# Gated recurrence of a hybrid decoder step: decays multiplied up over doubling blocks in place, instead of by logarithms, scans and exponentials

### What does this kernel compute?

```python
f = lb + (1.0 - lb) * jax.nn.sigmoid(fr)      # forget gates, per position, head and key
rk = 1.0 - f                                  # keys
rlogf = jnp.log(f)

def gla_chunk(S0, q, k, v, logf):
    b = jnp.cumsum(logf, axis=1)
    ...
    diff = b[:, :, None] - b[:, None, :]
    decay = jnp.exp(jnp.where(causal[None, :, :, None, None], diff, -jnp.inf))
    scores = jnp.einsum('bthk,bshk,btshk->bths', q, k, decay)
    o = jnp.einsum('bths,bshv->bthv', scores, v) + jnp.einsum('bthk,bhkv->bthv', q * jnp.exp(b), S0)
    b_last = b[:, -1]
    S = jnp.exp(b_last)[..., None] * S0 + jnp.einsum('bshk,bshv->bhkv', k * jnp.exp(b_last[:, None] - b), v)
    return o, S
```

### What does the change do?

The levels run the other way, from half size 1 up to 64, and the factors are products of forget gates. At level n each block of 2 x 2^n positions has, per head and key, the product of the gates of its first and second half (`decays_of`); `block_decays` multiplies neighbours to get the next level's. After the level's score matmuls have read queries and keys, `update` multiplies the queries of every second half by the first half's product, and the keys of every first half by the second half's, in place. After seven levels the queries hold the decay from the chunk's start and the keys the decay to its end, which the chunk steps use as they are. Logarithms, scans, differences, exponentials and the three tiles `X0`, `X1`, `X2` are gone. `level_queries` gives the queries their own position's gate after the diagonal. Levels lie in blocks 3, 4, 5, 7, 8, 9 and 10 (before: 4, 6, 7, 9, 10, 12, 13), chunk steps begin in block 11 (before: 14), the stage has 18 steps (before: 20), and the tail's products run in blocks 3 to 7. The sample states `s0` have a place of their own and are loaded when the input projection is done. The diff, cut:

```diff
-    HALVES = [64, 32, 16, 8, 4, 2, 1]
+    HALVES = [1, 2, 4, 8, 16, 32, 64]
+    DECAYS_AT = [0, 0, 264, 396, 462, 496, 512, 520]
...
-    STEPS = 20
+    STEPS = 18
...
-    PE_AHEAD = {1: [("diagonal", 0)], 2: [("diagonal", 1)], 4: [("level", 0, 0)], 6: [("level", 1, 0)],
-                7: [("level", 2, 0)], 9: [("level", 3, 0), ("level_tail", 3)], 10: [("level", 4, 0), ("level_tail", 4)],
-                12: [("level", 5, 0), ("level_tail", 5)], 13: [("level", 6, 0), ("level_tail", 6)]}
...
+    LEV_READY = 30
+    CHUNK0 = 11
+    LEVEL_IN = [3, 4, 5, 7, 8, 9, 10]
+    PE_AHEAD = {1: [("diagonal", 0)], 2: [("diagonal", 1)], **{b: [("level", n, 0)] for n, b in enumerate(LEVEL_IN)}}
+    PE_AMID = {2: [("v_turn", 3), ("v_turn", 4)], **{b: [("level", n, 1)] for n, b in enumerate(LEVEL_IN)},
+               **{CHUNK0 + c: [("decayed", c)] for c in range(5)}}
+    PE_BEHIND = {CHUNK0 + c: [("rec_out", c), ("state", c)] + ([("rank1", c)] if c < 3 else []) for c in range(5)}
...
+    ACT_BEHIND = {0: ["v_sample", "k_sample"], 2: [("v_turn", 3), ("v_turn", 4)],
+                  **{CHUNK0 + c: [("decayed", c)] for c in range(5)}, 17: ["att_hi"]}
+    DVE_AHEAD = {0: ["keys"], 1: [("block_decays", 1)], 2: [("block_decays", 3)], 3: [("block_decays", 5)],
+                 **{b + 1: [("scores", n, 1), ("update", n, 1)] for n, b in enumerate(LEVEL_IN)}}
+    for n in range(5):
+        PE_BEHIND[3 + n] = [("tail", n)]
+        DVE_AHEAD[4 + n] = DVE_AHEAD.get(4 + n, []) + [("tail", n)]
+    DVE_BEHIND = {0: [("block_decays", 0)], 1: [("diagonal", 0), ("queries", 0), ("block_decays", 2)],
+                  2: [("diagonal", 1), ("queries", 1), ("block_decays", 4)],
+                  **{b: [("scores", n, 0), ("update", n, 0)] for n, b in enumerate(LEVEL_IN)},
...
+                  17: ["att_lo"]}
...
-                def level(lev, hp):
+                def head_pair_products(ps, hp):
 
...
                     for m in range(8):
                         h, c = 2 * hp + m // 4, m % 4
                         mm = pe.matmul(ps[:, m * P:(m + 1) * P], K[:, h, c * P:(c + 1) * P], B[:, h, c * P:(c + 1) * P],
                                        start=True, stop=True)
...
+                def level(n, hp):
+
+                    ps = rec_begin(("level", n, hp))
+                    wait_level(pe, L, n, hp)
+                    rec_finish(head_pair_products(ps, hp), ("level", n, hp))
...
-                    if n == 22:
-                        for h in range(4):
-                            wait(act, "forget", L, 4, h + 1)
-                            act.activation(log_f[:, h, :], B[:, 4 + h, 0:TP], ACT.Ln).then_inc(S["log_forget"], 1)
...
-                def level_exp(lev, half):
-
-                    hs, w = HALVES[lev], (512 if HALVES[lev] >= 16 else TP)
-                    wait(act, "lev_diff", L, 14, 2 * lev + half + 1)
-                    at = X[lev % 3][:, :, 0:w].rearrange("p h (b c) -> p h b c", c=2 * hs)
-                    at = at[:, :, :, 0:hs] if half else at[:, :, :, hs:]
-                    act.activation(at, at, ACT.Exp).then_inc(S["lev_exp"], 1)
...
+                def block_decays(n):
+
+
+                    wait(vec, "forget", L, 4, 4)
+                    if n:
+                        wait(vec, "decays_ready", L, 8, n)
+                    pairs, size = decays_of(n), 2 << n
+                    count = (TP if size <= 16 else 512) // size
+                    dst = last_decay[:, :, 0:4] if n == 6 else block_decay[:, :, DECAYS_AT[n + 1]:DECAYS_AT[n + 1] + count]
+                    TT(dst, pairs[:, :, :, 0], pairs[:, :, :, 1], ALU.mult).then_inc(S["decays_ready"], 1)
...
+                def update(n, hs, at, r0, w, done):
+
+                    pairs = decays_of(n)[:, at, r0 // (2 * hs):(r0 + w) // (2 * hs)]
+                    qv, kv = (src[:, at, r0:r0 + w].rearrange("p h (b c) -> p h b c", c=2 * hs) for src in (B, K))
+                    heads = at.stop - at.start
+                    first, second = (pairs[:, :, :, e:e + 1].broadcast_to((P, heads, w // (2 * hs), hs)) for e in range(2))
+                    TT(qv[:, :, :, hs:], qv[:, :, :, hs:], first, ALU.mult).then_inc(S[done], 1)
+                    TT(kv[:, :, :, 0:hs], kv[:, :, :, 0:hs], second, ALU.mult).then_inc(S[done], 1)
+
+                def level_update(n, hp):
+
+                    if n:
+                        wait(vec, "decays_ready", L, 8, n)
+                    wait_level(vec, L, n, hp)
+                    update(n, HALVES[n], slice(2 * hp, 2 * hp + 2), 0, 512, "lev_ready")
...
-                def level_diff(lev, half):
-
-                    xv, bv, qv, kv, hs, w = level_views(lev)
-                    if lev == 0 and half == 0:
-                        wait(vec, "decay_sum", L, 20, 20)
-                    mid = bv[:, :, :, hs - 1:hs].broadcast_to((P, 4, w // (2 * hs), hs))
-                    if half == 0:
-                        TT(xv[:, :, :, hs:], bv[:, :, :, hs:], mid, ALU.subtract).then_inc(S["lev_diff"], 1)
-                    else:
-                        TT(xv[:, :, :, 0:hs], mid, bv[:, :, :, 0:hs], ALU.subtract).then_inc(S["lev_diff"], 1)
-
-                def level_product(lev, half):
-
-                    xv, bv, qv, kv, hs, w = level_views(lev)
-                    wait(vec, "lev_exp", L, 14, 2 * lev + half + 1)
-                    if half == 0:
-                        TT(xv[:, :, :, hs:], xv[:, :, :, hs:], qv[:, :, :, hs:], ALU.mult).then_inc(S["lev_ready"], 1)
-                    else:
-                        TT(xv[:, :, :, 0:hs], xv[:, :, :, 0:hs], kv[:, :, :, 0:hs], ALU.mult).then_inc(S["lev_ready"], 1)
```

More of the change, by code:

```diff
@@ L143, in build @@
     BLOCKS = 17
-    STEPS = 20
+    STEPS = 18
     rec = ["v_sample", "k_sample", ("diagonal", 0), ("diagonal", 1), ("v_turn", 3), ("v_turn", 4)]
-    rec += [("level", lev, hp) for lev in range(7) for hp in range(2)]
+    rec += [("level", n, hp) for n in range(7) for hp in range(2)]
     for c in range(5):
@@ new lines, in build @@
+    PE_AHEAD = {1: [("diagonal", 0)], 2: [("diagonal", 1)], **{b: [("level", n, 0)] for n, b in enumerate(LEVEL_IN)}}
+    PE_AMID = {2: [("v_turn", 3), ("v_turn", 4)], **{b: [("level", n, 1)] for n, b in enumerate(LEVEL_IN)},
+               **{CHUNK0 + c: [("decayed", c)] for c in range(5)}}
+    PE_BEHIND = {CHUNK0 + c: [("rec_out", c), ("state", c)] + ([("rank1", c)] if c < 3 else []) for c in range(5)}
+    SAMPLE_OF = {CHUNK0 + 1: 0, CHUNK0 + 2: 1}
+    ACT_AHEAD = {CHUNK0 + 1 + c: [("rec_out", c)] for c in range(5)}
@@ new lines, in build @@
+    DVE_BEHIND = {0: [("block_decays", 0)], 1: [("diagonal", 0), ("queries", 0), ("block_decays", 2)],
+                  2: [("diagonal", 1), ("queries", 1), ("block_decays", 4)],
+                  **{b: [("scores", n, 0), ("update", n, 0)] for n, b in enumerate(LEVEL_IN)},
+                  CHUNK0: [("v_blk", 0)], CHUNK0 + 1: [("state", 0), ("sample_state", 0), ("v_blk", 1)],
+                  CHUNK0 + 2: [("state", 1), ("sample_state", 1), ("v_blk", 2)], CHUNK0 + 3: [("state", 2)],
+                  CHUNK0 + 4: [("state", 3), ("sample_state", 2), ("v_blk", 3)], CHUNK0 + 5: [("state", 4)],
+                  17: ["att_lo"]}
@@ L189, in build @@
+    DVE_BEHIND[3] = DVE_BEHIND[3] + [("block_decays", 6)]
     items += ["rec_sums"] + [("rec_spread", h) for h in range(4)]
@@ L311, in place_n @@
             return nc.alloc_sbuf_tensor_at(name, shape, f32, offset=base_n + offset)
-        X0 = place_n("X0", [P, 4, TP], 0)
-        X1 = place_n("X1", [P, 4, TP], 16 * TP)
+        s0 = place_n("s0", [P, 2, NB, P], 0)
+        K = place_n("K", [P, 4, T], 8192)
         Atail = nc.alloc_sbuf_tensor_at("Atail", [16, 4, 16], f32, offset=base_n + 32 * TP)
[L316 to L319, removed]
+        block_decay = place_n("block_decay", [P, 4, 520], KT * TB)
         gate_out = place("gate_out", [P, 2, T], o_ss + 2 * TB)
@@ L323, in build @@
         v_tok = place("v_tok", [P, 5, 512], 6 * TB)
-        log_f = place("log_f", [P, 4, TP], 6 * TB + 3 * 2048)
         decayed = place("decayed", [P, 2, 512], 6 * TB + 5 * 2048)
@@ L425, in wait_rec_drained, with wait_level @@
             eng.wait_ge(rec_drained[REC[name] % 2], L * REC_ODD[REC[name] % 2] + REC[name] // 2 + 1)
+        def wait_level(eng, L, n, hp):
+            eng.wait_ge(S["lev_ready"], L * LEV_READY + (hp + 1 if n == 0 else 4 * n + 2 * hp))
         def turn_tile_of(s):
@@ L445, in pv_tile @@
             return work[0][:, 0:128]
-        tail_tile = acc[0][0:16, 1, 32:96]
+        tail_tile = acc[0][0:16, 1, 320:384]
         def squared(h):
@@ L613, in _ @@
                     if h < 2:
-                        wait_rec_filled(sync, L, ("level", 6, 1))
-                        wait(sync, "tail_filled", L, 5, 5)
+                        wait_unit(sync, L, UC + 15)
                         hold(sync)
@@ L619, in _ @@
                         hold(sync)
-                        wait(sync, "pv_filled", L, BLOCKS, 14 + h)
```

(153 more changed lines are left out.)

11 lines of the change are left out of this document (3 added, 8 removed).

### Where does the old version spend its time?

One profiled execution on the slowest core, in us unless ns is written; L12 is line 12 of the kernel. 1 busy time (PEld: TensorE's weight loads), 2 busy tenths in 40 slices (PEclk: granted clock), 3 DMA queues, 4 the chain that ended last, 5 costly groups with the idle time before them and its releaser, 6 DMA issues.

```text
span 2093.1 us, 40077 instructions
## 1 busy us (share of the span) xinstructions
PE 1986.6 (95%) x15610; PEld 1885.6 (90%) x15610; DVE 1180.7 (56%) x2150; ACT 773.1 (37%) x1207; POOL 760.6 (36%) x418
## 2 busy tenths in 40 slices
PE   6999999888899999999999999998889999999998
PEld 6988999866799999999998889997678999999998
DVE  4577788686556442154337787885764654413531
ACT  4343232466333342222423342235752343322222
POOL 2632357200144443443465223650002434444332
PEclk9999999899899999999999999998998999999999
DMA  6232245202333232322342323541033332233322
GB/s 164 87 92 66 71 118 169 85 1 83 113 94 88 86 87 82 102 87 73 91 142 61 85 60 82 150 132 55 1 107 109 107 91 85 78 89 100 90 67 85
DMA packets 310126, 189.18 MB, mean 90 GB/s; under 512 B 15992, under 2 KB 295768, under 8 KB 308976
## 3 DMA queue, kind: packets, MB, share of 16 engines
q1 hardware_dynamic: 300368, 160.51, 26.9%
q0 software_dynamic: 4224, 16.78, 2.4%
q10 hardware_dynamic: 5408, 10.16, 1.4%
HBM read 167.47 MB, written 18.10 MB: 89 GB/s over the span
## 4 chain that ended last, share of the span: by engine, by line
PE 80%; DVE 7%; issue 5%; ACT 4%; POOL 3%; DMA 1%; POOLq 0%; SPq 0%; DVEq 0%; ACTq 0%
PE acc L839 64%; PE work L1227 3%; POOL w_lo L685 2%; PE work L800 2%; PE work L978 1%; PE work L1175 1%; POOL k_sel L751 1%; DVE std L1957 1%; PE work L1081 1%; PE acc L1143 1%; PE work L865 1%; PE work L1262 1%; ACT pT L1765 1%; PE work L1043 1%; DVE mix L2605 1%
## 5 line engine op out<-in xcount | busy, mean ns | idle before, releaser
L685 POOL TENSOR_TENSOR w_lo<-raw,w_hi 128x1024 fp32r<-128x1024 f32 (+3 forms) x290 | 623.2, 2149 | 1212.5 <-ACT w_hi L1435 1207.8
L839 PE MATMUL acc<-normed,w_hi 128*128 128x268 f32 x5696 | 958.2, 290 | 3.3 <-POOL w_lo L685 1.6
L839 PEld LDWEIGHTS acc<-normed,w_hi 128*128 128x128 f32 x5696 | 801.6, 190 | 26.8 <-issue 20.0
L1435 ACT ACTIVATE w_hi<-raw 128x1024 fp32r<-128x1024 f32 (+1 forms) x286 | 289.1, 1011 | 936.9 <-PE acc L839 936.9
L839 PE MATMUL acc<-normed,w_lo 128*128 128x268 f32 x2848 | 585.7, 287 | 0.0
L839 PEld LDWEIGHTS acc<-normed,w_lo 128*128 128x128 f32 x2848 | 446.4, 189 | 0.0
L839 PE MATMUL acc<-hidden,w_hi 128*128 128x268 f32 x1408 | 231.4, 286 | 0.0
L839 PEld LDWEIGHTS acc<-hidden,w_hi 128*128 128x128 f32 x1408 | 197.0, 188 | 0.0
L839 PE MATMUL acc<-hidden,w_lo 128*128 128x268 f32 x704 | 144.1, 286 | 0.0
L2642 DVE TENSOR_TENSOR hidden<-act_f,hidden 128x536 f32 x44 | 92.8, 2110 | 51.1 <-ACT hidden L1855 51.1
L2635 DVE TENSOR_TENSOR silu<-silu,rnorm 128x536 f32<-128x536 f32 x44 | 83.4, 1895 | 59.1 <-ACT silu L1852 59.1
(11 more groups left out here) (345 smaller groups left out, 2789.9 us busy)
## 6 DMA issues: line engine op xcount, KB each, us to landing
raw<-in_w_in_dram SPq DMA_DIRECT2D x90, 512.0 KB, 3.8
raw<-in_w_gu_dram SPq DMA_DIRECT2D x88, 512.0 KB, 3.8
raw<-in_w_down_dram SPq DMA_DIRECT2D x32, 384.0 KB, 3.3
raw<-in_w_down_dram SPq DMA_DIRECT2D x32, 320.0 KB, 3.0
gate_scratch<-gate_out ACTq DMA_DIRECT2D x32, 268.0 KB, 3.1
normed<-gate_scratch SPq DMA_DIRECT2D x4, 2144.0 KB, 9.9
raw<-in_w_o_dram SPq DMA_DIRECT2D x16, 512.0 KB, 4.0
raw<-in_w_pa_dram SPq DMA_DIRECT2D x16, 256.0 KB, 3.4
```

The source lines that it names most:

```text
L685: pool.tensor_tensor(w_lo[s][:, 0:kt, :], raw[slot][:, 0:kt, :], w_hi[s][:, 0:kt, :].bitcast(f32), ALU.subtract).then_inc(lo_done, 1)
L839: mm = pe.matmul(acc[o][:, half, 0:HT], w[s][:, k, :], mov[:, part, k0 + k, half * HT:(half + 1) * HT], start=start and n == 0, stop=stop ...
L1435: act.activation(w_hi[slot % 2][:, 0:kt, :], raw[slot][:, 0:kt, :], ACT.Copy).then_inc(hi_done, 1)
```

### How fast was the old version?

| what | value |
| --- | --- |
| time, median of three (lowest, highest) | 2098.29 us (2093.8, 2099.89) |
| span of the profiled execution | 2093.1 us |
| TensorE matmul busy | 1986.6 us (95%) |
| VectorE busy | 1180.7 us (56%) |
| ScalarE busy | 773.1 us (37%) |
| GpSimd busy | 760.6 us (36%) |
| mean granted TensorE clock | 0.975 of full speed |
| share of the chain that ended last: TensorE, VectorE, ScalarE | 80%, 7%, 4% |

### Did it help?

Run time went down by 1.7%.

The changed kernel takes 2060.82 us (median, 2056.76 to 2061.33) against 2097.39 us for the kernel before on the same chip: 0.9825 of its time, with a 95% interval of 0.981 to 0.9841. The medians lie 36.6 us apart. The two profiled executions lie 33.9 us apart, 2093.1 and 2059.2 us. Ratios are what to compare; where times and ratios tell different things, both are given.

What follows compares the result with a forecast made beforehand. It took TensorE's idling in the attention blocks, while levels pass VectorE and ScalarE, as the limit. Per layer 10 us of idle and 4 us of low clock go, 28 us for two layers: 2070 us, range 2055 to 2085.

Steps and rivals of the forecast that it cites:

- The place: Both layers' attention blocks with the recurrence between them: TensorE idles 14.9 us in the first layer's stretch, 13.2 us in the second's.
- the path: Each level passes VectorE and ScalarE (difference, exponential, product) before its score matmuls; a 3.56 us pause was cited.
- The sum: Per layer 10 us of idle time and 4 us of low clock, 14 us; 28 us for two layers.
- the idle term: TensorE's idle time in the level stretch: of 14.9 us per layer some 10 us go.
- the clock term: Matmuls at the low clock after pauses, 3.75 us where others take 2.02 us: an estimated 4 us per layer return.
- the waits for the turned probabilities: TensorE's waits for turned attention probabilities in the stage: claimed to stay, so no gain was counted.
- Its terms for VectorE: Per layer, some 34 us of products and differences removed; about 17 us of in-place products and 5 us of block products added.
- the 15 to 20: Work that VectorE and ScalarE were each said to lose per layer, some 15 to 20 us.
- the stop at ScalarE inside a level: The exponential between a level's difference and product: claimed to go, with no separate size given.
- the chunk steps that start three blocks earlier: End of the recurrence in each layer: chunk steps move under attention blocks, counted as a gain without its own size.
- The feared outcome: In-place updates expose 3 us at each of 14 levels: 42 us idle instead of 28.1, 2112 us; chance of slower 0.03.

### Why was the prediction right?

**The main cause.** The kernel gained 36.6 us (2097.39 to 2060.82; in the traces the two mixed stages gave 30.4 of 33.9 us), chiefly because VectorE has less to do between two score copies. A level's scores of the two head pairs go through one tile that TensorE fills and VectorE empties, so the two engines alternate, and whatever VectorE has in its queue beyond its slack ends up on TensorE's path. Of the 10.1 us that TensorE paused ahead of score matmuls in the first layer's stage, 8.5 us ended 0.1 us after such a copy; 2.6 us of pauses are left. The change cut VectorE's busy time by 37.6 us over both layers. With 28 meaningless additions put back on VectorE, 32.6 us of work, the kernel took 2082.97 us when they stood ahead of the first copy and 2088.99 us when they stood behind it: 70% and 84% of the gain were gone. With 41 us of meaningless exponentials put back on ScalarE, in the attention blocks that hold levels, it took 2064.07 us: some 3 us more, or 24% of the gain by the ratio to the kernel before on that chip.

**The place was named rightly, the path only in part.** The prediction said that TensorE idles in the mixed stage because a level goes through VectorE and ScalarE (difference, exponential, product) before its score matmuls. The pauses ahead of score matmuls did fall from 10.1 to 2.6 us in the first layer, and with VectorE's load back they were 11.4 us. But only 1.6 of the 10.1 us ended with a level's products; the rest ended with the copy of earlier scores out of the tile, which in the three longest pauses (1.5 to 3.6 us) had stood behind other products in VectorE's queue.

**The sum.** It put 10 us per layer on idle time and 4 us on the low clock, 28 us in all. The stage gave 14.7 and 15.7 us: 9.5 and 7.7 us of idle time, and 5.2 and 8.0 us of busy time for the same 906 matmuls. So the total held, the idle term was somewhat high, and the clock term low. That the idle term came so close is partly luck. In the first layer the pauses ahead of score matmuls gave 7.5 us, the waits for the turned probabilities, which the prediction said would stay, gave 3.4 us, smaller waits gave 2.5 us, and a new wait of 4.0 us at the stage's end took back more than the second. With the pauses down to 2.6 us the granted clock in the level stretch is 1.00, that is 2.4 GHz, where it had been 0.91 and 0.89, a mix of 1.2 and 2.4 GHz; over the whole stage it is 0.93. Not all of the busy time hangs on these pauses: with ScalarE's load back, and pauses no longer than in the changed kernel, the second layer's stage was busy 107.1 us instead of 103.6, at a clock of 0.90. The sixteen groups of score matmuls of the first layer took 37.7 us before and 33.6 us after.

**A term that was left out.** Ahead of each stage ScalarE took the logarithms, and loaded a table for them and another one behind them. These are rows of ScalarE in the kernel before (start us, us):

```profile
400.77 1.28 ACT L1617 ACT_TABLE_LOAD   x1 [0.46 <-ACT gate_out L1635]
402.07 2.25 ACT L1617 ACTIVATE log_f<-proj_rec 128x528 f32<-128x528 f32 x4
404.75 0.63 ACT L1435 ACTIVATE w_hi<-raw 128x512 fp32r<-128x512 f32 x1 [0.44 <-PE acc L839]
405.51 1.28 ACT L1635 ACT_TABLE_LOAD   x1
406.81 0.65 ACT L1635 ACTIVATE gate_out<-gate_out 128x536 f32<-128x536 f32 x1
```

The second load and what hung on it delayed the first softmax. From the stage's third pair of query-key matmuls to the transposes of the keys it was 4.90 us before (408.85 to 413.75) and 3.36 us after (407.52 to 410.88), so 1.5 us per layer, about 3 us of the 36.6; in the second layer it is 1.6 us. The Trainium skill, "ScalarE: Activation LUTs", section "What ACT_TABLE_LOAD costs", gives 1283 ns for a table load; the trace agrees with 1.28 us.

**VectorE's work was priced too low on both sides.** The prediction took half of 1.22 us, 0.61 us, for a half-sized product, 17 us for the 28. They take 0.67 to 0.72 us each, 19.1 us per layer. Its terms for VectorE, 34 us off and 17 and 5 us on, make 12 us and not the 15 to 20 that it went on with. The stage lost 18.1 us of VectorE's time (91.1 to 73.0), as the scans of the logarithms (5.8 us) and four more products (4.8 us), which the sum left out, went too. The Trainium skill, "VectorE: DVE Perf Modes", section "The TRN2 errata", gives (N+151)/0.96 ns for an fp32 addition of two tensors in SBUF, which for N = 512 is 691 ns by its figures; the products of 512 elements in this trace, 0.67 to 0.72 us, agree.

**Three of the reasons were wrong or not shown.** First, the prediction counted the stop at ScalarE inside a level as one of the costs. ScalarE's load, put back in the blocks with levels, returned some 3 us (24% of the gain by the ratios); what the exponentials cost as a step that a level must wait for, apart from their load, was not tried. Second, it said that the waits for the turned probabilities stay; they fell from 7.2 to 3.8 us. In three blocks without a level, exponentials had stood on ScalarE ahead of the copy of these probabilities; with the new arithmetic in the old places the waits in the same blocks are 2.7 us shorter per layer. That ScalarE's exponentials caused them is read from the traces, not shown by a run. Third, it counted the chunk steps that start three blocks earlier as a gain. With levels and chunks back in their old blocks the kernel took 2057.81 us, no slower than the changed one. What the earlier chunks save at the end returns as a wait of 4.0 us per layer: the last chunk's matmuls used to cover the splitting of the attention result into high and low parts, and now nothing does.

**The feared outcome did not come.** It was 3 us exposed at every level because the in-place update must wait for the matmuls that read its tile. The longest pause ahead of a level matmul is 0.9 us: the other pair's matmuls and the attention block cover the update, as the prediction said. All pauses ahead of level matmuls that are left end 0.1 us after a score copy, none with an update. But the margin is thin: 2.5 us more on VectorE per level, and pauses of up to 2.3 us are there again.

**What stays open.** With both loads back the kernel took 2087.53 us, some 8 us less than the kernel before on that chip (2095.57 us). By the traces the logarithms are worth about 3 us, and the exponentials ahead of the turned probabilities about 5 us in two layers; against them stands the new wait of 4.0 us per layer. VectorE's last 5 us of work, the exponentials as a step of the chain, the levels' new order, and the copy's place (5.6 us by the medians, when it alone was moved in the kernel before) were not separated.

### What carries over to other kernels?

When two engines hand one tile back and forth, look at everything that the emptying engine has queued between two copies, not at its share of the span: VectorE was busy only 56% of the program, and yet 32.6 us more work on it cost 22 to 28 us. To find out which of two helpers is the limit, put back the removed load on each alone as instructions that nothing needs, in the places where the removed work stood: here ScalarE's went only into blocks where TensorE had other work, and its part stays open. Moving the work to another place in the same queue (5.6 us here) is worth much less than removing it.

### What did the runs show of the hardware?

The predicated copy of 128x512 scores takes 1.3 us at the two finest levels and 0.7 us at the others, although it moves as many elements (changed kernel, VectorE's timeline: second level, first pair; then third level, first pair):

```profile
436.97 1.30 DVE L2415 COPY_PREDICATED Asc<-level_mask,work 128x512 f32<-128x512 uint8 x1 [1.19 <-PE work L1213]
...
444.11 0.70 DVE L2415 COPY_PREDICATED Asc<-level_mask,work 128x512 f32<-128x512 uint8 x1 [0.76 <-PE work L1213]
```

The runs of adjacent elements are 1 and 2 long at these two levels, and 4 or more at the others. In the kernel before, these slow copies stood at the last two levels, where its pause of 3.56 us was. Whether moving them to the start of the stage gained anything was not tried by itself.
